# Where the conditioning dot products run in a fused two-block transformer kernel

**Trace summary.** How to read it: one execution, slowest core, us unless ns; L and a number is a source line. 1 busy time by engine, 2 the same in 40 slices (tenths; PEclk the granted TensorE clock), 3 DMA queues, 4 the chain that set the end, 5 groups by cost and what they waited for, 6 DMA issues and landing times.

```text
span 2355.2 us, 32265 instructions
## 1 busy us (share of the span) xinstructions
PE 2186.5 (93%) x13320; PEld 1646.6 (70%) x13320; DVE 1331.9 (57%) x2487; ACT 317.6 (13%) x610; POOL 214.0 (9%) x264
## 2 busy tenths in 40 slices
PE   6999898989999998799997978999999997999997
PEld 3577753433333333799976858799989995578996
DVE  4667432321111111678856565688869866757774
ACT  2133100111111111100001332000000001340000
POOL 0000021223223232000000000000000000000000
PEclk9999899999999999899997969999999998999998
DMA  9865359989999986466665400475746563413541
GB/s 372 306 234 225 149 200 414 404 339 385 387 389 373 382 344 240 204 241 224 221 247 186 144 0 1 146 265 211 273 160 252 196 221 137 161 65 133 172 156 50
DMA packets 85969, 542.28 MB, mean 230 GB/s; under 512 B 24540, under 2 KB 24796, under 8 KB 33472
## 3 DMA queue, kind: packets, MB, share of 16 engines
q1 hardware_dynamic: 48448, 413.49, 45.8%
q0 software_dynamic: 36656, 124.83, 14.4%
q10 hardware_dynamic: 720, 1.91, 0.2%
HBM read 634.49 MB, written 27.26 MB: 281 GB/s over the span
## 4 chain that ended last, share of the span: by engine, by line
PE 81%; DVE 9%; DMA 8%; issue 1%; ACT 1%; POOL 0%; SPq 0%; DVEq 0%; POOLq 0%; ACTq 0%
PE ps L1187 30%; PE ps L1108 13%; PE ps L1137 6%; PE ps L976 3%; PE ps L1242 3%; PE ps L839 3%; PE ps L1205 3%; PE ps L1337 2%; DMA ring<-in_exp_up,moe_expert_rows 2%; DMA ring<-in_mod_w 2%; PE ps L1087 2%; PE ps L865 1%; DVE ring L2078 1%; DVE ring L2162 1%; PE ps L1550 1%
## 5 line engine op out<-in xcount | busy, mean ns | idle before, releaser
L1187 PEld LDWEIGHTS ps<-h,ring 128*128 128x128 f32 x4480 | 500.9, 192 | 0.2
L1187 PE MATMUL ps<-h,ring 128*128 128x128 f32 x4480 | 500.9, 275 | 0.0
L2078 DVE TENSOR_TENSOR ring<-ring 128x512 f32<-128x512 f32 (+4 forms) x412 | 350.5, 869 | 41.3 <-DMA ring<-moe_rows 22.6
L1108 PE MATMUL ps<-ring,h 128*64 128x512 f32 x1536 | 347.0, 605 | 13.8 <-DMA ring<-in_exp_up,moe_expert_rows 7.2
L1108 PEld LDWEIGHTS ps<-ring,h 128*64 128x64 f32 x1536 | 112.7, 140 | 232.2 <-issue 232.0
L2162 DVE SCALAR_TENSOR_TENSOR ring<-ring,ada_acc 128x1024 f32<-128x1024 f32 x152 | 179.8, 1223 | 51.1 <-DMA ring<-in_mod_w 39.2
L2472 DVE COPY hidden<-ps 128x256 f32<-128x256 f32 x48 | 20.4, 424 | 306.8 <-PE ps L1118 306.8
L1137 PE MATMUL ps<-ring,hidden 128*64 128x512 f32 x768 | 177.1, 603 | 7.2 <-DMA ring<-in_exp_down 4.9
L1187 PE MATMUL ps<-ring 128*128 128x128 f32 x1464 | 166.7, 275 | 0.0
L1187 PEld LDWEIGHTS ps<-ring 128*128 128x128 f32 x1464 | 165.4, 192 | 0.2
L1957 POOL DMA_DIRECT2D ring<-in_mod_w x72 | 38.7, 539 | 1044.6 <-DVE ring L2162 757.5
(11 more groups left out here) (433 smaller groups left out, 2619.3 us busy)
## 6 DMA issues: line engine op xcount, KB each, us to landing
ring<-in_exp_up SPq DMA_DIRECT2D x64, 2048.0 KB, 11.1
ring<-in_mod_w POOLq DMA_DIRECT2D x72, 1024.0 KB, 6.5
ring<-in_exp_down SPq DMA_DIRECT2D x32, 2048.0 KB, 9.8
ring<-in_ffn_gate SPq DMA_DIRECT2D x44, 1024.0 KB, 4.8
ring<-in_ffn_up SPq DMA_DIRECT2D x44, 1024.0 KB, 5.9
ring<-in_ffn_down SPq DMA_DIRECT2D x32, 1024.0 KB, 5.0
ring<-in_ada_late POOLq DMA_DIRECT2D x16, 1024.0 KB, 5.7
ring<-in_hyb_in SPq DMA_DIRECT2D x16, 1024.0 KB, 4.9
```

What stands on the lines that cost most here:

```text
L1108: last = mm(b[64 * e:64 * e + 64, :], xt[:, k // 2, k % 2, 64 * e:64 * e + 64], ws[e][:, k, :], start=k == 0, stop=k == KT - 1)
L1187: ins = mm(dst, a[:, kt, :], b[:, kt, :], start=first and n < 2 and kt == 0, stop=last and n > 4 and kt == half - 1)
L2078: return V.tensor_tensor(out_, a, b, op)
```

**Old kernel.**

| what | value |
|---|---|
| median of 3 runs | 2350.71 us (2350.44 to 2353.17) |
| profiled execution, its own time | 2356.96 us |
| its span | 2355.2 us |
| TensorE matmul busy | 2186.5 us (93%) |
| VectorE busy | 1331.9 us (57%) |
| share of the chain that ended last | PE 81%, DVE 9%, DMA 8% (loads of mod_w 2%) |
| 72 tiles of mod_w, median time from issue to landing | 6.5 us |
| longest load of mod_w in the hybrid mixer's part of the chain | 9.21 us, from 1218.16 us |
| granted TensorE clock, 1256.70 to 1270.30 and 1270.30 to 1276.00 us | 0.50 and 0.50 |
| granted TensorE clock, 1290.00 to 1320.00 us | 1.00 |

**Computes.**

```python
def adaln_sublayer(x, m, f, ln_g, ln_b):
    shift, scale, gate = m[:, None, 0], m[:, None, 1], m[:, None, 2]
    y = f(x * (1 + scale) + shift)
    return layer_norm(DEEPNORM_ALPHA * x + (1 + gate) * y, ln_g, ln_b)

def second_block(x, c, ...):
    cs = jax.nn.silu(c)
    for layer in range(DEPTH_2):                      # DEPTH_2 = 2
        mod = (cs @ mod_w[layer] + mod_b[layer]).reshape(bsz, N_SUB, 3, D_MODEL)
        x = adaln_sublayer(x, mod[:, 0], lambda u: 0.5 * swiglu(u, ...), ...)
        ...
        x = adaln_sublayer(x, mod[:, 1], hybrid_mixer if layer % 2 == 0 else mla_mixer, ...)
        x = adaln_sublayer(x, mod[:, 2], lambda u: 0.5 * swiglu(u, ...), ...)
    return x
```

**Patch.** The lists are cut anew. Three items of each layer's list run at the end of the feed-forward layers `ffn0`, `ffn1` and `ffn2`, after the vector work on the third output tile and ahead of the wait for the last one. The hybrid mixer keeps nine items, seven at its beginning and two at the norm of the delta rule's output. The latent attention mixer keeps two, ahead of its attention. The GpSimd queue asks for the first two tiles of `hyb` before it waits for the layer's input and loads its tables.

```diff
--- before.py
+++ after.py
@@ -425,7 +425,8 @@
             plan_mod(("ada", a))
         for m in range(FIRST_MODS):
             plan_mod(("first", m))
-        MODS = {"ffn0": (0, 12, 12), "hyb": (0, 24, 12), "ffn1": (1, 0, 14), "ffn2": (1, 14, 14), "mla": (1, 28, 8)}
+        MODS = {"ffn0": (0, 12, 12), "ffn0_end": (0, 24, 3), "hyb": (0, 27, 9), "ffn1": (1, 0, 14), "ffn1_end": (1, 14, 3),
+                "ffn2": (1, 17, 14), "ffn2_end": (1, 31, 3), "mla": (1, 34, 2)}
         MOD_SHARE = {"ffn0": [1, 1, 1, 1, 0, 1, 1, 1, 0, 0, 0], "ffn1": [1, 2, 1, 1, 0, 1, 1, 1, 0, 0, 0],
                      "ffn2": [1, 2, 1, 1, 0, 1, 1, 1, 0, 0, 0], "ffn3": [0] * FFN_UNITS}
         for tag, (l, j0, n) in MODS.items():
@@ -2006,10 +2007,10 @@
                                              YB[i % 4], None, bounds_check=8 * T - 1, oob_is_err=False).then_inc(
                     S(f"y_out{i % 4}"), 16)
 
-            def mod_loads(tag):
+            def mod_loads(tag, a0=0, z=None):
 
                 l, j0, n = MODS[tag]
-                for a in range(n):
+                for a in range(a0, z or n):
                     mod_load((tag, a), A["mod_w"][l, j0 + a])
 
             for i in range(LOOKAHEAD):
@@ -2032,16 +2033,18 @@
 
             pool.wait_ge(S("x_ready"), 2)
             mod_loads("ffn0")
+            mod_loads("ffn0_end")
+            mod_loads("hyb", 0, 2)
             pool.wait_ge(S("u_ready"), 5)
             nc.gpsimd.memset(CIN[:, :, 0:3], 0.0).then_inc(S("pads_zero"), 1)
             pool.dma_start(IKW[:, :, :].rearrange("p k n -> p (k n)"), A["hyb_ikw"]).then_inc(S("tables_in"), 16)
             pool.dma_start(KCH, A["k_chunk"].rearrange("p (a n) -> p a n", a=9)).then_inc(S("tables_in"), 16)
             pool.dma_start(HSEL[0:4], A["k_heads"].rearrange("p (a n) -> p a n", a=4)).then_inc(S("tables_in"), 16)
 
-            mod_loads("hyb")
+            mod_loads("hyb", 2)
             pool.wait_ge(S("u_ready"), 12)
-            mod_loads("ffn1")
-            mod_loads("ffn2")
+            for tag in ("ffn1", "ffn1_end", "ffn2", "ffn2_end"):
+                mod_loads(tag)
             pool.wait_ge(S("u_ready"), 17)
             pool.dma_start(KROT, A["k_rot"][:, :]).then_inc(S("rot_in"), 16)
             mod_loads("mla")
@@ -2714,6 +2717,8 @@
                     if n:
                         dve.wait_ge(S("squared_part"), 4 * k - 2)
                     tell(tt_(SUMS[n], SUMS[n], src[:, 4:6], AD), "summed", 2 * k - 1 + n)
+                if f"{ffn}_end" in MODS:
+                    mods(f"{ffn}_end", 0, MODS[f"{ffn}_end"][2])
                 full(f"{ytag}3")
                 product(6).then_inc(S("centered"), 1)
                 freed(product(7), f"{ytag}3")
@@ -2755,7 +2760,7 @@
                     ins = ts_(dst[:, qt, :], CHKF[:, :], s_chc[:, qt:qt + 1], ALU.is_le)
                 link(ins)
 
-            mods("hyb", 0, MODS["hyb"][2])
+            mods("hyb", 0, MODS["hyb"][2] - 2)
             b = full("hy_iw")
             freed(V.tensor_copy(IWAB, b[:, 0:32].rearrange("p (t n) -> p t n", t=2)), "hy_iw")
             link(ts_(IWAB[:, :, 0:8], IWAB[:, :, 0:8], float(np.float32(IDX_HEADS ** -0.5)), M))
@@ -2936,6 +2941,7 @@
             dve.wait_ge(S("delta_squared"), 1)
             dve.wait_ge(S("bz_silu"), 2)
             link(stt(BZ, OT, col("gdn_g"), BZ, M, M))
+            mods("hyb", MODS["hyb"][2] - 2, MODS["hyb"][2])
             b = full("gn")
             freed(ts_(RR[0:4, 0:T], b[0:4, 0:T], 1.0 / P, M, NORM_EPS, AD), "gn")
             inverse(RR[0:4, 0:T], "delta")
@@ -2968,7 +2974,6 @@
             tell(ts_(MCOS[R96], NN, -1.0, M, float(np.float32(math.pi / 2)), AD), "angles", 1)
             visible(MNM)
             link(ts_(MNM, MNM, -NEG, M, NEG, AD))
-            mods("mla", 0, 2)
             b = full("mq_ms")
             freed(ts_(MTMP[:, 0:T], b[:, 0:T], 1.0 / 384, M, NORM_EPS, AD), "mq_ms")
             b = full("mkv_ms")
@@ -2993,7 +2998,7 @@
                 b = full(f"mr{n}")
                 freed(tt_(two(MTMP[R96]), two(b[R96]), over(MSIN[R96], 2), M), f"mr{n}")
                 tell(tt_(dst, dst, two(MTMP[R96]), AD), "q_rotated", n + 1)
-            mods("mla", 2, MODS["mla"][2])
+            mods("mla", 0, MODS["mla"][2])
             attention("mla", 16, MLOG, MPRB,
                       lambda lg, b, h: stt(lg, b, float(np.float32(C_QK ** -0.5)), flat(MNM), M, AD))
             wait(dve, uses["mla_o7"].free)
```

**Predicted.** The vector engine, itself bounded by loads, was taken to bound the hybrid mixer's beginning. Sum: 2350.7 - 14.0 (stall 13.3, clock 0.7) - 1.6 (latent attention) + 0.7 (feed-forward ends) = 2335.8 us; predicted 2336, between 2331 and 2342.

**After the run.** The edit saved 0.58% of the run time.

The changed kernel takes 2339.01 us (median of 20 runs), the kernel before 2353.68 us (median of 20 runs beside them). The ratio is 0.9942, with a 95% interval from 0.9928 to 0.9956: about 14 us faster. The profiled execution took 2337.45 us, its span is 2335.7 us.

The account below looks back on a forecast made before the run.

Parts of the forecast that it names:

- The stall goes, 13.3 us: Hybrid mixer's beginning: with seven items instead of twelve, nearly all of TensorE's 13.6 us stall before its third index-product pair goes.
- It is waiting for tiles that makes the items long: Hybrid mixer's beginning: the vector engine is bounded by loads; after the first two, each of twelve items waits for its tile.
- 0.7 us more from a higher clock: Behind the stall at the index products: the clock, 0.50 there, should stay higher, gaining 0.7 us.
- The ends of the feed-forward layers lose 0.7 us: Three items in each 13.05 us wait for the last output tile; at the longest load, 9.2 us, each loses about 1.2.
- the strongest way to a slower kernel: Feed-forward ends: third tile late behind next layer's weights; at 14 us a load each slips about 6 us, 2353 us; slower 0.02.
- The delta rule's norm costs nothing: Two items take 4.9 us where 2.1 were idle; the scalar engine's root moves about 3 us, still before TensorE wants it.
- 1.6 us in the latent attention: Last mixer, six items become two: the vector engine comes to the scores' ready first half sooner, 1.6 us gained.

**Why the prediction was right.**

The main cause is the opening of the hybrid mixer. TensorE stood there for 13.61 us because the index weights' copy on VectorE came behind twelve conditioning items, and those were long through waiting for their tiles. With seven items in front, the stall is gone and the opening stretch, from the mixer's first matmul to the last index product, fell from 74.79 to 60.93 us. These 13.86 us are nearly all of the measured gain of about 14 (2353.68 to 2339.01 us, ratio 0.9942, 0.9928 to 0.9956). With the first layer's items alone regrouped, the stretch was 60.78 us and the kernel's ratio 0.9953 (0.9930 to 0.9976).

- *The stall goes, 13.3 us.* Right: the wait went from 13.61 to 0.16 us, and the stretch is 13.86 us shorter. In another execution with the same twelve items the stall was 10.63 us and the stretch 71.83 us, so in this stretch the change gains 10.9 us against that execution and 13.9 against the first.
- *It is waiting for tiles that makes the items long.* Shown. With the vector work of all twelve items and only two tiles loaded, the stretch was 61.28 us; with all tiles and half of the vector work it was 71.28 us. The DMA engines were 0.98 busy at 392 to 393 GB/s while the tiles came, serving the tiles, which GpSimd asks for, and the mixer's weights, which SP asks for: in the kernel before 7.10 MB on one queue and 6.24 on the other between 1218 and 1252 us. The Trainium skill says, in "DMA: Bandwidth & Descriptors", under "Issuing engines are not separate DMA queues", that transfers run on the same 16 engines and interleave whichever engine started them; the trace agrees, with both streams in that 0.98.
- *0.7 us more from a higher clock.* Wrong, and this is the step that failed: I took the clock of 0.50 behind the stall for the stall's doing. In the kernel before it had fallen ahead of the stall, during the first two pairs of index products (0.72 from 1252.40 to 1256.70 us). Without the stall it is 0.71 from 1247.10 us, over the same two pairs, 0.50 from 1251.60 to 1256.90, and 0.84 behind it, where it was 0.85. Two stretches of the kernel before, then three of the kernel after:

```profile
1252.40:1256.70 4.30, 3.63 (x17) 2.41 (x16) 2.38 (x4) 1.08 (x2) 0.00 (x0) 0.72 0.62 227
...
1276.06:1283.06 7.00, 7.00 (x29) 6.05 (x29) 6.62 (x18) 0.60 (x1) 0.00 (x0) 0.85 0.00 1
```

```profile
1247.10:1251.60 4.50, 3.67 (x17) 2.40 (x16) 1.87 (x6) 1.73 (x4) 0.00 (x0) 0.71 0.00 0
1251.60:1256.90 5.30, 5.14 (x17) 3.53 (x17) 3.52 (x8) 2.03 (x4) 0.00 (x0) 0.50 0.00 0
1256.90:1263.90 7.00, 7.00 (x28) 6.01 (x28) 6.38 (x16) 0.70 (x2) 0.00 (x0) 0.84 0.00 0
```

  (The columns are the stretch, its length, busy times with counts of PE, weight loads, DVE, ACT and POOL, granted clock, DMA share, GB/s.) The 192 matmuls that follow took 42.67 us before and 42.76 after. The 0.39 us of the last two pairs of products are no gift of the clock either, which was 0.50 over them both times; where they come from was not tried.
- *The ends of the feed-forward layers lose 0.7 us.* They lose nothing. Three items stand there, and the third one's tile is asked for only when the first is done. At the first end that tile landed by 6.5 us after it was asked for, and VectorE still waited 1.23 to 1.57 us for TensorE at each of the three. A late third tile was what I named as the strongest way to a slower kernel, and it needed a load of 14 us.
- *The delta rule's norm costs nothing.* Right: with two items ahead of it, the scalar engine's root ended 1.45 us before TensorE came to it. But the two items needn't be there for the gain: with all nine at the mixer's beginning the opening stretch was 60.85 us, in one execution.
- *1.6 us in the latent attention.* Mis-sized. VectorE comes to the first scores 1.48 us sooner, 0.98 us of it is left where the attention ends, and 0.5 is given back at the next feed-forward layer's first 64 matmuls, which took 15.64 us before and 16.14 after, at a granted clock of 0.90 (2125 to 2141 us) and 0.87 (2105 to 2121 us). It is not one execution's chance, as far as seven traces show: in the four kernels with eight items in the latent attention these matmuls took 15.49 to 15.64 us, in the three with two 16.14 to 16.16. Why the clock stands lower there was not tried.

  With the second layer regrouped alone, the kernel's ratio was 0.9992 (0.9970 to 1.0014), and its trace shows 0.6 us.

The predicted gain of 14.9 us comes close because its one large term was right; the three small ones, 0.7 for the clock, 1.6 for the latent attention and -0.7 for the feed-forward ends, came out as 0, 0.5 and 0. That they add up so well is partly luck: the first two were 1.8 us too much and the last 0.7 too little. I had forecast 2336 us, between 2331 and 2342, counting from a median of 2350.7 us of three runs; in 20 runs the kernel before took 2353.68, and that is most of why the measured 2339.01 lies 3 us above the forecast. Why the clock dips where it does was not tried.

**What to carry to other kernels.**

Work that is put ahead of a critical step is priced by when its last piece ends, against when the other engine's result is due. Here each item cost 2.4 us of engine time but came only about every 5 us, and nine in front of the step were free, in one execution, where twelve cost 11 to 14 us. So look for the engine's idle stretches that are longer than the work and its load (13 us for three items here), and check which tile has to be asked for inside them.

Ending a wait of one engine gains about that wait, and not the time that the other engine saves: VectorE was through with its items some 24 us sooner (43.0 us into the stretch, not 67.1), TensorE, which had waited 13.61 us, could use 13.9.

**What the runs showed of the hardware that I had not expected.**

TensorE's granted clock fell to its lower level, 0.50, that is 1.2 GHz, during the index products also where it had been busy all the time at 1.00 (from 1239.90 to 1247.10 us, the kernel after) and stood still for 0.67 us at most. The last 3.64 us of that busy time were 32 matmuls of 16 columns each; whether they have a part in it was not tried.

```profile
1239.90:1247.10 7.20, 7.20 (x52) 6.73 (x50) 0.00 (x0) 0.98 (x2) 0.00 (x0) 1.00 0.83 314
```

The Trainium skill, "TensorE: Matmul & The Clock Gate", section "What's actually happening", says that the gate sets the clock by how busy the array has recently been, and that 1.2 GHz is where it rests. The trace agrees on the level, 0.50, but shows it with TensorE busy for 5.14 of 5.30 us by the profile.

Stages that are the same in all these kernels put the start of the hybrid mixer at times from 1195.96 to 1210.87 us, and the same attention and delta rule took 119.45 us in one execution and 123.64 in another, with granted clocks of 0.69 and 0.64 in the attention part. A gain of 14 us can hide in one execution; it shows in the stretch.
